# A decoder layer's weight stream: odd chunks issued by ScalarE into a queue of their own

**Profiler page.** How to read it: one execution, slowest core, us unless ns; L and a number is a source line. 1 busy time by engine, 2 the same in 40 slices (tenths; PEclk the granted TensorE clock), 3 DMA queues, 4 the chain that set the end, 5 groups by cost and what they waited for, 6 DMA issues and landing times.

```text
span 803.8 us, 10045 instructions; the slowest of 8 cores (796.0 to 803.8 us)
## 1 busy us (share of the span) xinstructions
PE 742.2 (92%) x3813; PEld 499.3 (62%) x3813; DVE 611.8 (76%) x706; ACT 491.9 (61%) x606; POOL 27.1 (3%) x32
## 2 busy tenths in 40 slices
PE   4979999899999999899999999999998898989995
PEld 4947978688688897555555555555544454545552
DVE  3789677655846558989888888787777777778895
ACT  4865434434443356787777776766666666566874
POOL 1101100000400000000000000000000000000000
PEclk9989999999999999999999999999999999999998
DMA  8996745749954639999999999999999999999980
GB/s 243 327 286 193 228 116 167 221 135 291 257 191 147 216 69 249 310 337 340 335 336 337 337 337 341 335 333 340 337 339 333 339 336 340 316 347 336 340 287 32
DMA packets 35331, 221.77 MB, mean 276 GB/s; under 512 B 3790, under 2 KB 4060, under 8 KB 10448
## 3 DMA queue, kind: packets, MB, share of 16 engines
q1 hardware_dynamic: 33044, 212.79, 81.6%
q0 software_dynamic: 2240, 8.35, 3.3%
HBM read 219.65 MB, written 1.47 MB: 275 GB/s over the span
## 4 chain that ended last, share of the span: by engine, by line
DMA 42%; PE 39%; DVE 13%; ACT 3%; issue 2%; SPq 1%; ACTq 0%; DVEq 0%
DMA raw_own<-in_weights 9%; DMA raw_probs<-in_weights 9%; DMA qu_rows<-in_weights 8%; DVE w_low L408 7%; PE banks L502 7%; PE banks L503 6%; PE banks L504 6%; PE banks L520 6%; PE banks L684 6%; DMA raw_late<-in_weights 4%; DMA queries<-in_weights 4%; DMA raw<-in_weights 4%; DMA products<-in_weights 3%; ACT w_high L906 2%; PE banks L541 2%
## 5 line engine op out<-in xcount | busy, mean ns | idle before, releaser
L502 PE MATMUL banks<-w_high,activations 128*66 128x512 f32 x592 | 236.8, 400 | 24.2 <-DVE w_low L408 20.9
L504 PE MATMUL banks<-w_high,activations 128*66 128x512 f32 x592 | 233.8, 395 | 0.0
L503 PE MATMUL banks<-w_low,activations 128*66 128x512 f32 x592 | 233.7, 395 | 0.0
L408 DVE TENSOR_TENSOR w_low<-raw,w_high 128x1024 fp32r<-128x1024 f32 x120 | 141.3, 1220 | 28.1 <-ACT w_high L906 27.8
L906 ACT ACTIVATE w_high<-raw 128x1024 fp32r<-128x1024 f32 x120 | 121.0, 1052 | 38.1 <-DMA raw<-in_weights 17.8
L502 PEld LDWEIGHTS banks<-w_high,activations 128*66 128x66 f32 x592 | 81.0, 137 | 96.9 <-DVE w_low L408 25.4
L504 PEld LDWEIGHTS banks<-w_high,activations 128*66 128x66 f32 x592 | 81.2, 137 | 56.8 <-issue 1.0
L408 DVE TENSOR_TENSOR w_low<-raw_own,w_high 128x1024 fp32r<-128x1024 f32 x84 | 98.7, 1221 | 20.7 <-ACT w_high L906 20.5
L503 PEld LDWEIGHTS banks<-w_low,activations 128*66 128x66 f32 x592 | 81.5, 138 | 50.1 <-issue 1.0
L906 ACT ACTIVATE w_high<-raw_own 128x1024 fp32r<-128x1024 f32 x84 | 85.2, 1054 | 29.0 <-DMA raw_own<-in_weights 24.2
L502 PE MATMUL banks<-w_high,x_high_own 128*66 128x512 f32 (+1 forms) x128 | 52.6, 411 | 11.0 <-DVE w_low L408 11.0
(11 more groups left out here) (243 smaller groups left out, 1020.5 us busy)
## 6 DMA issues: line engine op xcount, KB each, us to landing
raw<-in_weights SPq DMA_DIRECT2D x59, 1024.0 KB, 24.5
raw_own<-in_weights SPq DMA_DIRECT2D x42, 1024.0 KB, 33.6
raw_late<-in_weights SPq DMA_DIRECT2D x23, 1024.0 KB, 34.0
raw_probs<-in_weights SPq DMA_DIRECT2D x22, 1024.0 KB, 33.9
wide<-in_weights SPq DMA_DIRECT2D x17, 1024.0 KB
qu_rows<-in_weights SPq DMA_DIRECT2D x14, 1024.0 KB
queries<-in_weights SPq DMA_DIRECT2D x10, 1024.0 KB, 33.8
raw_x_high<-in_weights SPq DMA_DIRECT2D x7, 1024.0 KB, 27.6
```

What stands on the lines that cost most here:

```text
L408: eng.tensor_tensor(wls[s][:, q], raws[raw_slot(RAW_OF["w", c])][:, q], whs[s][:, q].bitcast(F32), ALU.subtract).then_inc(S["w_low"], 1)
L502: nc.tensor.matmul(out, hi, wh, start=first, stop=False)
L503: nc.tensor.matmul(out, hi, wl, start=False, stop=False)
L504: return nc.tensor.matmul(out, lo, wh, start=False, stop=last)
```

**Timings so far.**

| | before |
|---|---|
| median of 3 runs | 807.2 us (806.09, 807.2, 827.68) |
| the profiled execution, its own time | 805.58 us |
| its span on the slowest core | 803.8 us (cores 796.0 to 803.8) |
| granted TensorE clock of the cores | 0.986 to 0.993 |
| TensorE busy | 742.2 us (92%) |
| VectorE busy | 611.8 us (76%) |
| ScalarE busy | 491.9 us (61%) |
| DMA, mean over the span | 276 GB/s, 221.77 MB |
| share of DMA in the chain that ended last | 42% |

**Reference program.**

```python
def run_layer(h, p_i, pos0, pool_prefix, attend, lam_init, g_mix, w_in, w_out, ...):
    xn = rmsnorm(h, g_mix)
    proj = xn @ w_in                                        # 2048 x 4096
    q, k, v, u = jnp.split(proj, [...], axis=-1)
    ...
    o = attend(q, k, v, lam)
    pool_out, pool_state = pool_mixer(u, pool_prefix, pos0, w_pool, pool_scale)
    h = h + jnp.concatenate([o, pool_out], axis=-1) @ w_out  # 2048 x 2048
    gate, up = jnp.split(rmsnorm(h, g_ffn) @ w_gate_up, 2, axis=-1)   # 2048 x 11264
    h = h + (jax.nn.silu(gate) * up) @ w_down               # 5632 x 2048
    h = h + jax.nn.sigmoid(rmsnorm(h, g_ple) @ w_ple_gate) * (p_i @ w_ple_proj)   # 2048 x 2048, 256 x 2048
    return h, k, v, pool_state
```

**Change tried.** From chunk 61 on, the odd chunks (but for those that are the first in a slot) are skipped by SyncE and issued by ScalarE into its own queue. ScalarE does so behind its own high copies: when both halves of chunk n + 1 are copied, it looks whether the slot of chunk n is the next one of an odd chunk, waits for VectorE's low halves of chunk n, and issues. Which slot a chunk takes stays as it was.

```diff
+SECOND_QUEUE = {STREAM[RAW_BEFORE[RAW_OF["w", c]]][1]: c for c in range(61, CHUNKS, 2) if c not in FIRST_LOADS}
 SPLIT_SWITCH = VP0 + 5
...
+                    if c in SECOND_QUEUE.values() and kind == "w":
+                        continue
                     slot, before = raw_slot(r), RAW_BEFORE[r]
...
                     while done[0] < min(2 * n + halves, 2 * CHUNKS):
                         high_half(*divmod(done[0], 2))
                         done[0] += 1
+                        ready = done[0] // 2 - 2
+                        if done[0] % 2 == 0 and ready in SECOND_QUEUE:
+                            c = SECOND_QUEUE[ready]
+                            low_wait(act, ready, 0)
+                            low_wait(act, ready, 1)
+                            slot = raw_slot(RAW_OF["w", c])
+                            nc.scalar.dma_start(raws[slot][:, 0:CH], weights[source(c)]).then_inc(raw_landed[slot], 16)
```

**Forecast.** It took the weight stream from chunk 61, practically all in SyncE's one queue at 335 to 338 GB/s, as the bound. Four extra end chunks, 11 us, partly overlapped by existing waits, gave +4 us: 811 us, range 799 to 827 us.

**Effect.** The kernel now needs 1.4% more time.

| | before | after |
|---|---|---|
| median | 806.14 us (10 runs) | 817.17 us (10 runs) |
| span of the slowest core, profiled | 803.8 us | 815.3 us |
| mean span of the 8 cores, profiled | 799.2 us | 811.3 us |
| TensorE / VectorE / ScalarE busy | 742.2 / 611.8 / 491.9 us | 742.1 / 608.6 / 486.0 us |

The change makes the kernel slower: ratio 1.014, 95% interval [1.0121, 1.0159], about 11 us. In two of the ten runs of the changed kernel the cores of one die had a granted clock of 0.81 to 0.88 (840.91 and 853.93 us), and two runs of before stand apart too (819.1 and 827.68 us); the ratio is of the other runs alone. Busy times are almost the same (TensorE 742.2 and 742.1 us). The loss is waiting.

What follows compares the result with a forecast made beforehand.

Steps and rivals of the forecast that it cites:

- the stream's rate would stay: In the weight stream from chunk 61: issuing one chunk later, about 3 us against 34 us in line, leaves 335 to 338 GB/s.
- The strongest way to a faster kernel: Over 430 us of full stream: two queues keep more reads in flight, lifting 337 GB/s by 3%, about 13 us, to 794 us.
- ScalarE has room for the issues: During the stream: ScalarE, 64 to 74 us busy per 100 us, can take about 34 odd issues in 200 us.
- odd chunks would land early, by about five chunks: In the stream, if queues share engines evenly: about five of eleven flying slots hold unusable odd chunks; consumers trail up to five chunks.
- the lag costs nothing during the stream and is paid at the end: Consumers' lag costs nothing in bytes during the stream; at the end some ten chunks instead of six remain.
- The term that was mis-sized: At the stream's end: 11 us for extra chunks, part overlapping waits already there, so put at +4 us.
- four extra chunks at 2.8 us: After the last bytes land: four more chunks to work off at about 2.8 us each, 11 us before any overlap.
- the six that they were added to: At the end of the kernel before: the last six chunks, which TensorE took from 777 to 794 us.
- A second term: At the stream's end: the last bytes still land near 782 us, so no time is added.

**Why the prediction had the direction and missed the size.**

**The main cause.** The second queue hardly slows the stream; it changes which bytes land first. Most of the loss stands in the time after the last byte has landed: before, 5.1 us passed from there to VectorE's last low half, after 15.0 us (means of 8 cores), while the last byte itself landed 2.1 us later (782.4 and 784.5 us). Those 12.0 us make up the growth of the mean core, 799.2 to 811.3. At the last landing TensorE had 73 instructions left on the slowest core instead of 31, since about three odd chunks had come 19 us too early at the cost of the even ones beside them. With one queue and SyncE as its only issuer, but the odd chunks issued ahead of their turn, the time after the last landing was 15.1 us with 74 instructions left, and the kernel lost 8.5 us (813.78 against 805.27 us for the kernel before on that chip). So the order alone suffices for the longer end. The 2 us by which the last byte was late are not taken apart.

**That the stream's rate would stay: right, to within about 1%.** Between 400 and 700 us the DMA share stayed at 1.00, and the rate on the slowest core went from 335 to 338 GB/s to 332 to 335. The strongest way to a faster kernel, a rate 3% higher by more reads in flight, did not happen. (The Trainium skill, "DMA: Bandwidth & Descriptors", section "Issuing engines are not separate DMA queues", says that such DMAs run on the same 16 engines and interleave; the rates agree.)

**That ScalarE has room for the issues: right as far as shown.** All of ScalarE's issues took 334 to 378 ns on the slowest core. With the second queue for the odd chunks 61 to 129 alone the kernel took 796.38 us against 795.63, ratio 1.0004. With all weights in SyncE's queue and ScalarE issuing 64 byte loads instead, the kernel was slower by 1.6%, but through one or two cores in four of five executions, and the mean core rose by 4.5 us. In that run ScalarE also waited for each small load to land (5.0 us at the median) before it issued the next, which it does not do in the changed kernel. A cost of a few us stays open.

**That odd chunks would land early, by about five chunks: right in kind.** The prediction made this depend on the engines being shared evenly, and they were: the queues moved 74.26 and 68.08 MB, with some seven chunks in the first line and two in the second (estimated from the times to landing below, at a chunk per 6.2 us in each). The odd chunks landed 27 us, some nine chunks of the stream, before their use, which is four to five odd chunks in slots of their own. Their median time to landing was 13 us, the even ones' 41 us, where all had 34 us.

**That the lag costs nothing during the stream and is paid at the end: right.** With the second queue for half as many chunks, those from 131 on, the kernel lost the same 1.3% (805.74 against 795.63 us). With the earlier half, 61 to 129, it lost nothing: the consumers caught up, at 428 and 424 TensorE instructions per 100 us where the stream brings about 390.

**The term that was mis-sized.** The sum found four extra chunks at 2.8 us, 11 us, for the end, and then cut them to 4 us because part would overlap waits that are there already. That cut was the failed step; no row stood behind it. The measured end has 42 more instructions on the slowest core, 3.5 chunks, and the time after the last landing grew by 9.9 us on the mean core. There was nothing to overlap with: TensorE was busy 17.1 of the 18 us after the last landing. That the waits before that point cannot take such work either, as they are waits for the very bytes that come late, is argued and not measured. The four extra chunks were about right, though the six that they were added to were counted from 777 us, when bytes were still landing; at the last landing, at 786.6 us on that core, 2.6 chunks were left. A second term was put at nothing: the last bytes were to land when they did before, and they landed 2.1 us later. The range (799 to 827 us) held the time, but the forecast change was 4 us (811 less 807.2), and the measured one 11.

**What stays open.** When ScalarE issued the odd chunks into its queue nine chunks ahead of their use, they lay in SBUF for only 0 to 8 us, the mean time after the last landing fell to 7.7 us, and three cores took 794.8 to 798.4 us; yet the kernel was still 7 us above before (812.39 against 805.27 us). One core whose odd chunks lay for 2.6 us took 804.6 us, since its last byte landed at 785.3 us and not at 777 to 780. Whether that is ScalarE's issues, or how the cores' streams share the memory, was not taken apart.

**What to carry to other kernels.**

Where one queue keeps the DMA engines full, as here at a share of 1.00, a second one adds no bytes (335 GB/s on the mean core between 400 and 700 us, where before had 336). Here its line of about two chunks moved nearly as much as the other's seven, and so the second queue set the order of landing. Look at the time from landing to first use of each buffer: a lead on one kind of chunk is a lag on the other. In this kernel a lag against the stream cost nothing until the last byte had landed, and then nearly all of it: 3.5 chunks left over cost 9.9 us. So price it by the work that is left at that moment, without a discount. It does no harm if the order is put right early enough for the consumers to catch up, as with the second queue up to chunk 129 alone (ratio 1.0004).

**What the runs showed of the hardware.**

SyncE's issues into one group of slots, 400 to 760 us, in the kernel before (min/median/max ns).
```profile
L490 SPq DMA_DIRECT2D raw_own<-in_weights x32: 328/2504/7962, 407.0 to 750.2; - x32
```
The same view of the changed kernel.
```profile
L493 SPq DMA_DIRECT2D raw_own<-in_weights x16: 327/328/328, 414.4 to 754.2; - x16
```
Before, with some eleven chunks in its line (34 us to landing at 3.1 us a chunk), an issue held the engine for 2.5 us at the median and up to 8 us. After, no queue had that many and the issues took 0.33 us. The same was seen in one queue with a shorter line: with one queue and the odd chunks issued ahead of their turn, most groups of chunks landed 16 to 19 us after issue, and an issue took 0.35 us at the median and 1.4 us at most. The long issues before kept SyncE from nothing that a trace shows: the DMA share stayed at 1.00. That shorter line, half of the 34 us, still kept the DMA share at 1.00 and the rate at 337 GB/s between 500 and 700 us, so up to there the depth of the line before was slack. From 700 to 760 us the share was 0.98 to 1.00 and the rate 324 to 332 GB/s on the eight cores, where the kernel before had 1.00 and 336 to 341; whether the depth or the order did that is not shown.

A small load beside a full stream is not quick: 64 bytes, issued by ScalarE while SyncE's queue streamed at 340 GB/s, took 5.0 us to land at the median (3.9 to 6.4).
